# Four staging buffers for the convolution's input in a recurrent block, px of all slices ahead of py, and the taps of two slices in turn

### What does this kernel compute?

```python
z = u @ W['w_in'][l]                       # q, k, v, o, gates, xr, yg
xp = jnp.concatenate([conv_buf, xr.astype(f32)], axis=1)
xc = W['conv_b'][l] + sum(xp[:, j:j + T] * cw[j] for j in range(CONV_WIDTH))     # 4 taps
r = sigmoid(xb @ w_rg_a + b_rg_a);  i = sigmoid(xb @ w_rg_x + b_rg_x)            # xb: xc in 8 blocks
a = jnp.exp(-LRU_C * r * softplus(-lru_lambda))
b_in = jnp.sqrt(-jnp.expm1(2.0 * log_a)) * (i * xc)
h_l = associative_scan(a, b_in) + A * h0
y_l = rmsnorm(h_l) * g_lru_out * jax.nn.gelu(yg)
```

### What was edited?

`xet` has four buffers instead of two, one for each slice, so that copy and halo of a slice wait only for the same slice of the tile before. The scratch for GpSimd's DMA descriptors is halved to make room. TensorE makes px of all four slices, then py of all four, and the order in which the PSUM banks are used changes with it. VectorE's convolution takes two slices at a time and runs their taps alternately, and its places in VectorE's program move: the second slice of a pair is now done directly with the first, in part ahead of a scan or of evacuations of the down projection that came first before.

```diff
--- before.py
+++ after.py
@@ -38,7 +38,7 @@
 NXC = 6
 LASTG = 3
 RING = 31
-DMA_SCRATCH = 4096
+DMA_SCRATCH = 2048
 KSCALE = DH ** -0.5
 NR8 = 5
 LN_HALF = math.log(0.5)
@@ -83,6 +83,9 @@
 
     def note(self, *label):
         self.labels[label] = self.n
+
+    def note_as(self, new, old, *label):
+        self.labels[(new,) + label] = self.labels[(old,) + label]
 
     def at(self, *label):
         return self.labels.get(label, 0)
@@ -209,7 +212,7 @@
     hs_o = SB("l_hso", [128, 4, NSQ])
     assert top[0] <= tail_h + 2 * NTU * 512
     top[0] = lru0
-    xet = [SB(f"l_xet{i}", [128, 3 + 512]) for i in range(2)]
+    xet = [SB(f"l_xet{i}", [128, 3 + 512]) for i in range(4)]
     xcr = SB("l_xc", [128, NXC, 512])
     gr = SB("l_gr", [128, 4, 512])
     tmp = [SB(f"l_tmp{i}", [128, 512]) for i in range(2)]
@@ -660,8 +663,7 @@
                 for u in range(NTU):
                     pe_tail_unit(l, NTL - 1, u)
             if b >= 0:
-                for cc in range(4):
-                    pe_lru_in(l, b, cc)
+                pe_lru_in(l, b)
             pe_tail_down(l, t, range(0, 2))
             if g >= 0:
                 pe_lru_norm(l, g)
@@ -674,12 +676,10 @@
         pe_gate_rows(l, 0)
         pe_norm((l, "mix"), e)
         pe_qk(l, 0, 0)
-        for cc in range(4):
-            pe_lru_in(l, r, cc)
+        pe_lru_in(l, r)
         pe_lru_norm(l, q)
         pe_qk(l, 0, 1)
-        for cc in range(4):
-            pe_lru_in(l, e, cc)
+        pe_lru_in(l, e)
         pe_qk(l, 0, 2)
         for cc in range(4):
             pe_lru_gates(l, r, cc)
@@ -886,12 +886,12 @@
         for m in range(NKC):
             pe_out(l, NTL - 1, m)
 
-    def pe_lru_in(l, t, cc):
+    def pe_lru_px(l, t, cc):
 
         c0, n = TILES[t]
         wt = R8[w_lr(l, cc // 2) % NR8]
         o_ = (cc % 2) * 256
-        px, py = turn(l, "px", t, cc), turn(l, "gelu", t, cc)
+        px = turn(l, "px", t, cc)
         pe.wait_ge(*r8_has(w_lr(l, cc // 2)))
         pe.wait_ge(dve.done, dve.at("xn", (l, "mix"), t))
         pe.wait_ge(*bank_freed(l, "px", t, cc))
@@ -899,6 +899,13 @@
             k = pe.e.matmul(px[:, 0:n], lhsT=wt[:, kc, o_:o_ + 128], rhs=xn[:, kc, c0:c0 + n], start=(kc == 0),
                             stop=(kc == NKC - 1))
         k.then_inc(pe.done, pe.tick("px", l, t, cc))
+
+    def pe_lru_py(l, t, cc):
+
+        c0, n = TILES[t]
+        wt = R8[w_lr(l, cc // 2) % NR8]
+        o_ = (cc % 2) * 256
+        py = turn(l, "gelu", t, cc)
         pe.wait_ge(*bank_freed(l, "gelu", t, cc))
         for kc in range(NKC):
             k = pe.e.matmul(py[:, 0:n], lhsT=wt[:, kc, o_ + 128:o_ + 256], rhs=xn[:, kc, c0:c0 + n], start=(kc == 0),
@@ -906,6 +913,13 @@
         k.then_inc(pe.done, pe.tick("py", l, t, cc))
         if t == NTL - 1 and cc % 2 == 1:
             pe.note("used8", w_lr(l, cc // 2))
+
+    def pe_lru_in(l, t):
+
+        for cc in range(4):
+            pe_lru_px(l, t, cc)
+        for cc in range(4):
+            pe_lru_py(l, t, cc)
 
     def pe_lru_gates(l, t, cc):
         c0, n = TILES[t]
@@ -1273,11 +1287,10 @@
         npr = min(n, TP - c0)
         px = turn(l, "px", t, cc)
         act.wait_ge(pe.done, pe.at("px", l, t, cc))
-        if t > 0 or cc >= 2:
-            back = (t, cc - 2) if cc >= 2 else (t - 1, cc + 2)
-            act.wait_ge(dve.done, dve.at("xc", l, *back))
-            act.wait_ge(pool.done, pool.at("car", l, *back))
-        act.e.activation(out=xet[cc % 2][:, 3:3 + npr], in_=px[:, 0:npr], func=AF.Copy).then_inc(
+        if t > 0:
+            act.wait_ge(dve.done, dve.at("xc", l, t - 1, cc))
+            act.wait_ge(pool.done, pool.at("car", l, t - 1, cc))
+        act.e.activation(out=xet[cc][:, 3:3 + npr], in_=px[:, 0:npr], func=AF.Copy).then_inc(
             act.done, act.tick("xet", l, t, cc))
         if t == NTL - 1:
             act.e.activation(out=xes[:, cc, 3:7, :], in_=px[:, npr:n].rearrange("p (t b) -> p t b", b=NSQ),
@@ -1464,23 +1477,18 @@
                 for u in range(NTU):
                     dve_tail_unit(l, NTL - 1, u)
             if b >= 0:
-                dve_conv(l, b, 0)
+                dve_conv(l, b, (0, 1))
             if g >= 0:
                 dve_scan(l, g, 2)
-            if b >= 0:
-                dve_conv(l, b, 1)
-            if g >= 0:
                 dve_scan(l, g, 3)
                 dve_gate_out(l, g, 0)
                 dve_gate_out(l, g, 1)
-            elif b >= 0:
-                dve_conv(l, b, 2)
             dve_tail_down(l, t, 0)
             if g >= 0:
                 dve_gate_out(l, g, 2)
                 dve_gate_out(l, g, 3)
             elif b >= 0:
-                dve_conv(l, b, 3)
+                dve_conv(l, b, (2, 3))
             dve_tail_down(l, t, 1)
             dve_tail_down(l, t, 2)
             if g >= 0:
@@ -1509,21 +1515,19 @@
         dve_scan(l, q, 1)
         for kc in range(NKC):
             dve_norm((l, "mix"), e, kc)
-        dve_conv(l, r, 0)
         dve_scan(l, q, 2)
         dve_k(l, 0, 0)
-        dve_conv(l, r, 1)
+        dve_conv(l, r, (0, 1))
         dve_scan(l, q, 3)
         for cc in range(4):
             dve_gate_out(l, q, cc)
         dve_gate_sums(l, 0)
         for cc in range(4):
             dve_yl(l, q, cc)
-        dve_conv(l, r, 2)
         dve_k(l, 0, 1)
-        dve_conv(l, r, 3)
-        for cc in range(4):
-            dve_conv(l, e, cc)
+        dve_conv(l, r, (2, 3))
+        dve_conv(l, e, (0, 1))
+        dve_conv(l, e, (2, 3))
         dve_k(l, 0, 2)
         for cc in range(4):
             dve_gated(l, r, cc)
@@ -1784,32 +1788,43 @@
             dve_out(l, NTL - 1, m)
         dve.wait_ge(dve.done, dve.n)
 
-    def dve_conv(l, t, cc):
+    def dve_conv(l, t, ccs):
+
         v = dve.e
         c0, n = TILES[t]
         npr = min(n, TP - c0)
-        xe, xo = xet[cc % 2], xsl(t, cc)
-        cw = lambda j: V("conv_w", l, j * 4 + cc)
-        dve.wait_ge(pool.done, pool.at("halo", l, t, cc))
-        dve.wait_ge(act.done, act.at("xet", l, t, cc))
-        k = 4 * t + cc - NXC if t < NTL - 1 else 11
-        if k >= 0:
-            dve.wait_ge(dve.done, dve.at("yl", l, k // 4, k % 4))
-        v.tensor_scalar(out=xo[:, 0:npr], in0=xe[:, 3:3 + npr], scalar1=cw(3), scalar2=V("conv_b", l, cc),
-                        op0=ALU.mult, op1=ALU.add).then_inc(dve.done, dve.tick())
+        cw = lambda j, cc: V("conv_w", l, j * 4 + cc)
+        for cc in ccs:
+            dve.wait_ge(pool.done, pool.at("halo", l, t, cc))
+            dve.wait_ge(act.done, act.at("xet", l, t, cc))
+            k = 4 * t + cc - NXC if t < NTL - 1 else 11
+            if k >= 0:
+                dve.wait_ge(dve.done, dve.at("yl", l, k // 4, k % 4))
+            v.tensor_scalar(out=xsl(t, cc)[:, 0:npr], in0=xet[cc][:, 3:3 + npr], scalar1=cw(3, cc),
+                            scalar2=V("conv_b", l, cc), op0=ALU.mult, op1=ALU.add).then_inc(
+                dve.done, dve.tick("tap0", l, t, cc))
         for k in range(1, 4):
-            dve.wait_ge(dve.done, dve.n)
-            v.scalar_tensor_tensor(out=xo[:, 0:npr], in0=xe[:, 3 - k:3 - k + npr], scalar=cw(3 - k), in1=xo[:, 0:npr],
-                                   op0=ALU.mult, op1=ALU.add).then_inc(dve.done, dve.tick("xc", l, t, cc))
+            for cc in ccs:
+                dve.wait_ge(dve.done, dve.at(f"tap{k - 1}", l, t, cc))
+                v.scalar_tensor_tensor(out=xsl(t, cc)[:, 0:npr], in0=xet[cc][:, 3 - k:3 - k + npr],
+                                       scalar=cw(3 - k, cc), in1=xsl(t, cc)[:, 0:npr], op0=ALU.mult,
+                                       op1=ALU.add).then_inc(dve.done, dve.tick(f"tap{k}", l, t, cc))
+        for cc in ccs:
+            dve.note_as("xc", f"tap{3}", l, t, cc)
         if t == NTL - 1:
-            xcs = xo[:, npr:n].rearrange("p (t b) -> p t b", b=NSQ)
-            dve.wait_ge(act.done, act.at("xes", l, t, cc))
-            v.tensor_scalar(out=xcs, in0=xes[:, cc, 3:7, :], scalar1=cw(3), scalar2=V("conv_b", l, cc),
-                            op0=ALU.mult, op1=ALU.add).then_inc(dve.done, dve.tick())
+            xcs = lambda cc: xsl(t, cc)[:, npr:n].rearrange("p (t b) -> p t b", b=NSQ)
+            for cc in ccs:
+                dve.wait_ge(act.done, act.at("xes", l, t, cc))
+                v.tensor_scalar(out=xcs(cc), in0=xes[:, cc, 3:7, :], scalar1=cw(3, cc), scalar2=V("conv_b", l, cc),
+                                op0=ALU.mult, op1=ALU.add).then_inc(dve.done, dve.tick("stap0", l, t, cc))
             for k in range(1, 4):
-                dve.wait_ge(dve.done, dve.n)
-                v.scalar_tensor_tensor(out=xcs, in0=xes[:, cc, 3 - k:7 - k, :], scalar=cw(3 - k), in1=xcs,
-                                       op0=ALU.mult, op1=ALU.add).then_inc(dve.done, dve.tick("xc", l, t, cc))
+                for cc in ccs:
+                    dve.wait_ge(dve.done, dve.at(f"stap{k - 1}", l, t, cc))
```

(14 more changed lines are left out.)

### What does the profiler show before the change?

The page is one execution under the profiler, slowest core; times in us unless marked ns, Lnnn a source line. Parts: engine busy times, 40 slices in busy tenths (PEclk is TensorE's granted clock), DMA queues, the critical chain, the costliest instruction groups (busy, mean ns, idle before and its releaser), DMA issues.

```text
span 2850.5 us, 41049 instructions; the slowest of 8 cores (2847.2 to 2850.5 us)
## 1 busy us (share of the span) xinstructions
PE 2621.4 (92%) x14608; PEld 1247.1 (44%) x14608; DVE 1386.3 (49%) x2439; ACT 815.0 (29%) x1390; POOL 331.9 (12%) x498
## 2 busy tenths in 40 slices
PE   6899999865998999999999999998659989999997
PEld 2444444422444444444444444443235544444443
DVE  2333255675666354442444144466756655443426
ACT  3301115654444211111220101255545431101013
POOL 0000001242223000000000000022332210000000
PEclk9999999986999999999999999999779989999998
DMA  7422030023003533231212132100310144131203
GB/s 175 75 46 45 16 54 1 1 45 55 1 1 52 96 67 76 59 60 23 45 23 45 23 60 38 17 1 4 61 32 1 31 75 78 53 72 47 45 1 123
DMA packets 36614, 129.76 MB, mean 46 GB/s; under 512 B 8512, under 2 KB 8896, under 8 KB 28736
## 3 DMA queue, kind: packets, MB, share of 16 engines
q0 software_dynamic: 16640, 90.86, 19.1%
q1 hardware_dynamic: 19776, 36.27, 4.1%
HBM read 199.99 MB, written 17.98 MB: 76 GB/s over the span
## 4 chain that ended last, share of the span: by engine, by line
PE 82%; DVE 7%; ACT 5%; issue 4%; POOL 1%; DMA 0%; DVEq 0%; ACTq 0%; SPq 0%; POOLq 0%
PE ps L569 20%; PE ps L574 19%; PE ps L595 19%; PE ps L943 4%; PE ps L733 4%; PE ps L615 3%; PE ps L620 3%; PE ps L761 3%; PE ps L638 2%; PE ps L499 2%; DVE xn L1365 2%; DVE l_xc L1802 1%; DVE l_xc L1831 1%; PE ps L899 1%; PE ps L904 1%
## 5 line engine op out<-in xcount | busy, mean ns | idle before, releaser
L569 PE MATMUL ps<-xn,r 128*128 128x512 bf16 (+1 forms) x3040 | 615.1, 346 | 9.9 <-DVE xn L1365 7.4
L1388 DVE TENSOR_TENSOR f_h<-f_sg,ps 128x512 bf16<-128x512 f32 (+1 forms) x380 | 226.7, 597 | 794.8 <-PE ps L574 733.4
L574 PE MATMUL ps<-xn,r 128*128 128x512 bf16 (+1 forms) x3040 | 610.2, 344 | 0.0
L1031 ACT ACTIVATE f_sg<-ps 128x512 f32<-128x512 f32 (+1 forms) x380 | 199.1, 525 | 1267.2 <-PE ps L569 1149.5
L595 PE MATMUL ps<-f_h,f_r 128*128 128x512 bf16 (+1 forms) x3040 | 551.0, 344 | 1.1 <-DVE x L1410 0.9
L1410 DVE SCALAR_TENSOR_TENSOR x<-ps,x 128x512 f32<-128x512 f32 (+1 forms) x560 | 328.2, 599 | 212.1 <-PE ps L595 203.2
L569 PEld LDWEIGHTS ps<-xn,r 128*128 128x128 bf16 x3040 | 262.9, 99 | 300.3 <-issue 24.6
L574 PEld LDWEIGHTS ps<-xn,r 128*128 128x128 bf16 x3040 | 265.1, 98 | 288.8 <-issue 3.3
L595 PEld LDWEIGHTS ps<-f_h,f_r 128*128 128x128 bf16 x3040 | 261.0, 98 | 288.7 <-issue 1.7
L733 PE MATMUL ps<-xn,r 128*128 128x512 bf16 (+1 forms) x640 | 139.4, 376 | 38.6 <-ACT t_h L1292 9.9
L1365 DVE SCALAR_TENSOR_TENSOR xn<-x,vec,rs 128x512 bf16<-128x512 f32 (+1 forms) x240 | 156.8, 711 | 36.1 <-ACT rs L1003 36.1
(11 more groups left out here) (203 smaller groups left out, 2354.9 us busy)
## 6 DMA issues: line engine op xcount, KB each, us to landing
r<-wgu POOLq DMA_DIRECT2D x44, 1024.0 KB, 15.7
f_r<-wdn POOLq DMA_DIRECT2D x44, 512.0 KB, 10.1
r<-win POOLq DMA_DIRECT2D x8, 1024.0 KB, 13.3
s_F<-sCT SPq DMA_DIRECT2D x16, 512.0 KB, 5.1
oCT<-s_F SPq DMA_DIRECT2D x16, 512.0 KB, 2.8
yT<-x SPq DMA_DIRECT2D x4, 2048.0 KB, 8.8
x<-xT SPq DMA_DIRECT2D x3, 2048.0 KB, 13.4
r<-wlr POOLq DMA_DIRECT2D x4, 1024.0 KB, 13.2
```

Of the source, the lines that this page charges most:

```text
L569: i = pe.e.matmul(pg[:, 0:n], lhsT=wt[:, kc, jj * 128:(jj + 1) * 128], rhs=xn[:, kc, c0:c0 + n], start=(kc == 0), stop=(kc == NKC - 1))
L574: i = pe.e.matmul(pu[:, 0:n], lhsT=wt[:, kc, 256 + jj * 128:256 + (jj + 1) * 128], rhs=xn[:, kc, c0:c0 + n], start=(kc == 0), stop=(kc == ...
L1031: act.e.activation(out=sg[u % 2][:, 0:n], in_=ps[(b0 + 2 * u) % 7][:, 0:n], func=AF.Silu).then_inc(act.done, act.tick("sg", l, f, g, u))
L1388: dve.e.tensor_tensor(out=hg[:, jl, c0:c0 + n], in0=sg[u % 2][:, 0:n], in1=ps[(b0 + 2 * u + 1) % 7][:, 0:n], op=ALU.mult).then_inc(dve.don ...
```

### How fast was the old version?

| | |
|---|---|
| median of 3 runs | 2851.18 us (2851.04 to 2851.69) |
| profiled execution, its own time | 2851.62 us |
| its span on the slowest core | 2850.5 us (cores 2847.2 to 2850.5) |
| TensorE busy | 2621.4 us, 92% |
| VectorE busy | 1386.3 us, 49% |
| ScalarE busy | 815.0 us, 29% |
| GpSimd busy | 331.9 us, 12% |
| chain that ended last | TensorE 82%, VectorE 7%, ScalarE 5%, issue 4%, GpSimd 1% |

### Faster or slower?

About level: a run takes 0.23% less time than it did.

The changed kernel took 2845.36 us (median of 12 runs) against 2851.26 us (median of 12 runs of the kernel before): a ratio of 0.9977, 95% interval 0.9967 to 0.9987. That is 0.23% or some 6.6 us faster; 18 us had been forecast. The profiled execution took 2844.46 us against 2851.62 us, and its span is 2843.3 us against 2850.5 us. (Some executions, five of the changed kernel's 12 among them, had a lower clock on one die and took longer: the medians take them in, all ratios leave them out, and no profile here is of such a one.)

What follows compares the result with a forecast made beforehand. The prediction took the kernel as bound by TensorE, which waits where the change acts. Credits of 8 us (down projections), 2 us (fourth turn) and 8 us (prelude) made 18 us: 2833 us, range 2822 to 2847.

Steps and rivals of the forecast that it cites:

- the tail's term: Third and fourth tile's turns: 8 us credited for GELU waits at the down projections, 2 us for the small tile's evacuations.
- the GELU's bank: Down projections of the last feed-forward group: TensorE's four waits for a GELU-emptied bank, 15.0 us, nearly all open; 8 credited.
- the small tile's evacuations: Fourth turn: convolution 3 no longer just ahead of these evacuations, for which TensorE waits 5.6 us; 2 us credited.
- the strongest way to the other side: Pairs delay scans, three evacuations and casts, 3 us in three turns of two layers: 18 against 10, 2859 us; slower 0.05.
- The GELU waits: TensorE's waits for GELU-emptied banks, 15.0 us at down projections and 9.9 us in the prelude, should nearly all open.
- GELUs that stand behind late staging copies: ScalarE: third and fourth staging copies wait for first and second slices' convolutions; table load and GELUs stand behind them.
- the second q/k pair's wait for the GELU: Prelude of the heads: two waits, 9.9 us, open and carry on to the third k copy; 8 us credited.
- the work moved behind the second: Prelude: convolutions of slices 2 and 3 behind the second k copy, 3 us moved back, which alternate taps return.
- The weight loads: TensorE waits 9.6 us for them; issued behind the last convolution's cast, they move forward with it.
- The smaller descriptor scratch: Halved scratch for GpSimd's DMA descriptors: put at nothing.
- a dependent tap: VectorE's convolutions: each tap now starts after its forerunner's end and a gap near 0.1 us.

### Why the prediction had the direction right and the size wrong

**The main cause.** The change gained 6.6 us and not 18 because its convolutions by pairs cost some 14 us in the tail's turns (one turn for each tile of tokens, the third and fourth being those with a recurrence to finish), where the waits for the GELU had been opened. With the tail's convolutions put back to one slice at a time and to their old places, and all else of the change kept, the kernel took 2832.05 us in its profiled execution, against 2844.46 us for the full change and 2851.62 us for the kernel before; its ratio to the kernel before is 0.9928 (0.9906 to 0.9949), that of the change 0.9977 (0.9967 to 0.9987). Counted from one norm's matmul on TensorE to the next, its two turns in two layers are together 13.9 us shorter than the full change's. Some 5 of the 13.9 us are not waits: TensorE was busy for 213.0 us in these turns with the full change and for some 208 us (an estimate, as a few matmul records are missing) with single slices. In the first layer's third turn the 36 matmuls behind these waits took 9.62 us at a granted clock of 0.82, and 7.93 us at 1.00 before the change. No run parts the clock from the waits ahead of it.

**The step that failed: the tail's term.** The prediction credited 10 us to the tail, 8 for the GELU's bank and 2 for the small tile's evacuations, and counted nothing against it for the pairs. The turns got 4.2 us longer instead. What was mis-sized is the pairs' price there, 0 against 13.9 us. The credit itself was near in its sum: with single slices in the tail these turns are 9.6 us shorter than in the kernel before. But that is luck in part. The 2 us are not in it, since in that kernel the wait for the small tile's evacuations is back (6.2 us, against 5.6 us before), so the GELU's 8 us were put too low. And in the full change, where this wait fell to 0.2 us, the same evacuations end later than before, at 600.92 instead of 599.08 us. The prediction had named the pairs' price as the strongest way to the other side (scans, evacuations and casts held back, 18 us), and gave it a small chance instead of a term in the sum. The pairs alone, added to the kernel before, made it slower: 2865.34 us, ratio 1.0047 (1.0029 to 1.0065).

**How the pairs cost it.** Two ways, and an edit for each was tried alone on the full change:
- The first convolution of a turn ends with its pair. GpSimd's cast of it started at 508.73 us instead of 505.04 (first layer, third turn), and the product for the fourth scan, which needs nothing of the cast, stands behind it in GpSimd's queue. Scan, fourth square and the statistics matmul follow: TensorE waited 2.06 and 3.01 us there, where it had waited 3.50 us for the GELU before. With products and squares put ahead of the casts the turns were 9.1 us shorter (2835.66 us in all). I had expected about twice that. What was left is, by the trace, the pair's hold on the two scans; no run tries that alone.
- The block of the second pair stands ahead of three evacuations. ScalarE's square, its table load and the SiLU of the next turn wait for them, and the next gates' matmul for the SiLU, 3.64 us. With the pair put behind the evacuations the turns were 5.9 us shorter (2838.98 us). Not all of this is the pair's price: the kernel before waited 3.39 us at the same place, behind one convolution instead of two, and the edit moves both back. ScalarE's idle time ahead of the square was 3.53 us before, 5.37 us with the change and 1.65 us with the edit, so about half of what opened there had been the pair's.

The two add up to some 15 us, but for that reason this is no check on the 13.9 us of single slices. They were not tried together. Nor was GpSimd's new order tried with single slices, where TensorE still waits 2.86 us for the fourth square.

**The GELU waits opened, as predicted.** 15.0 us at the down projections and 9.9 us in the prelude are gone from TensorE's waits. The reason given for the first, GELUs that stand behind late staging copies, holds in full for the third turn only. Two rows of ScalarE before, the last copy and the GELUs behind it:

```profile
511.12 0.60 ACT L1280 ACTIVATE l_xet<-ps 128x512 f32<-128x512 f32 x1 [5.46 <-DVE l_xc L1802]
...
513.03 2.06 ACT L1292 ACTIVATE m_yl<-ps 128x512 bf16<-128x512 f32 x4
```

In the fourth turn the GELUs also write over data that VectorE must have used: with four buffers the copies are over at 572.6 us, but the table load ahead of the GELUs starts at 581.96, behind VectorE's products. It does not hurt, as with px ahead of py the early banks are px banks. With px and py alternately TensorE waited 5.2 us there, and that turn took 2.3 us more.

**The prelude: mechanism right, and a little more than credited.** The prediction credited 8 us, and the preludes gained 11.5 us in two layers. It said that the second q/k pair's wait for the GELU would open by the order of the banks and carry on to the third k copy, and that the alternate taps would return the work moved behind the second. Both parts are needed. With four buffers and pairs but px and py alternately the preludes gained 2.7 us, with px first but single slices everywhere 3.0 us, and with both 11.5 us. In the first case VectorE waits for TensorE's second k, in the second VectorE itself is late: from the second k copy or the tap ahead of it to the third k copy it takes 17.32 us with single slices and 13.97 us with pairs. The work returned is thus 3.35 us, where the prediction had put 3. In the preludes, too, the clock has a part: TensorE was busy for 98.4 us in both layers against 104.3 us before, with 488 matmuls against 490, at a granted clock of 0.73 and 0.74 against 0.70 and 0.69. No run parts this from the rest of the gain.

**The weight loads were to move forward with the last cast.** They did not: they are issued behind that cast of the fourth turn, at 599.04 us against 598.59, because the pair ends no earlier than the last convolution did. TensorE's waits for these weights rose from 9.6 to 11.8 us. The smaller descriptor scratch was put at nothing and not tried by itself. The kernel with single slices in the tail keeps it and took 2832.05 us, and the three loads' issue took 1.67 us against 1.80 us before, so nothing here points to a cost; that it had none is not shown.

### What carries over to other kernels?

Before you group work to make an engine's chain denser, follow the first result of the group: its consumer may stand in another in-order queue ahead of work that has nothing to do with it. VectorE was 20.6 us less busy after the change, and TensorE waited more. Where two things each hold the same step, the gain of either alone tells little: here 2.7 and 3.0 us apart became 11.5 us together. And a mechanism that one can name and price as the strongest objection belongs in the sum, with its likely size.

### What did the runs show of the hardware?

A tap that depends on the one before starts some 0.2 us later than an independent one. In the kernel before and after, the first without work of GpSimd beside it, the second with a cast of GpSimd's beside its last tap only (VectorE, first layer):

```profile
595.43 2.47 DVE L1802 SCALAR_TENSOR_TENSOR l_xc<-l_xet,vec,l_xc 128x512 f32<-128x512 f32 x3
```

```profile
526.33 4.06 DVE L1809 SCALAR_TENSOR_TENSOR l_xc<-l_xet,vec,l_xc 128x512 f32<-128x512 f32 x6
```

Each tap here takes 0.75 us. The three dependent ones start (2.47 - 0.75) / 2 = 0.86 us apart and the six alternate ones (4.06 - 0.75) / 5 = 0.66 us apart. So a dependent tap starts 0.11 us after the end of the one before, as the prediction put it, but an independent one starts 0.09 us before that end, and alternation saves 0.2 us and not 0.1 us for each tap. On the small tile it is worth much too: its four convolutions in the first layer took 10.8 us one by one (651.99 to 662.75 us before) and 7.6 us in pairs (652.27 to 659.89 us, short waits for carries included). The Trainium skill, VectorE: DVE Perf Modes, section "The DRAIN you can't avoid", reports eight copies at the same 13.88 us with a semaphore after each or only after the last; the taps here differ from that in that each waits for the semaphore of the tap whose output it reads, and there the wait has a price.

GpSimd's operations stretch while VectorE works on two inputs in SBUF. A cast of the changed kernel, beside VectorE's last tap and scan, took 2.07 us. The same cast of another slice, beside evacuations that read one of their inputs from PSUM, took 0.60 us:

```profile
530.93 0.60 POOL L1996 CAST m_yl<-l_xc 128x512 bf16<-128x512 f32 x1
```

The square took 1.95 us at 512.23 us, beside VectorE's scan and product, and 1.03 us at 516.53, with VectorE idle for most of it. The Trainium skill, SBUF — State Buffer, section "SBUF: two separate sides", says that the pair of ports that VectorE and GpSimd share is locked for a whole instruction and that the other engine blocks meanwhile. These durations agree with that, though no row shows the lock itself, and the stretch lengthens the very chain of cast, product and square that the pairs had made critical.
